# HGRN heads as two streams: projections of the next two heads issued inside the chains of the first two

## Chip, cores and metric

The kernel runs on all 8 cores of one Trainium2 chip. Each core runs the same program on its own part of the batch: one of the 8 prompts (2048 tokens) and 16 of the 128 one-token samples. There is no exchange between cores. The metric is the time on the device of the slowest core, in microseconds (us). Five engines work on a core, each through its own instructions in program order: TensorE (PE, matmuls), VectorE (DVE), ScalarE (ACT), GpSimd (POOL, which here issues the weight loads) and SyncE (SP, which issues the other DMAs).

## The reference, cut to what matters

The model has two layers. The change lies in layer 1, `layer_c`: an input projection of 1024 columns into 16 heads of 128 for `q`, `fx`, `v` and `gate`, a recurrence with a forget gate (HGRN2), and an output projection.

```python
u = rmsnorm(h, norm_w) @ w_in
q, fx, v, gate = jnp.split(u, [HK_C, 2 * HK_C, 2 * HK_C + D_C], axis=-1)
g = jnp.logaddexp(jnp.log(lb), jnp.log1p(-lb) + jax.nn.log_sigmoid(fx))
k = (1.0 - lb) * jax.nn.sigmoid(-fx)
o, new_c = hgrn2_scan(q * (DK_C ** -0.5), k, v, g, s_c)
o = o * lax.rsqrt(jnp.mean(o * o, axis=-1, keepdims=True) + EPS)
o = o.reshape(Bsz, L, D_C) * c_norm_w * jax.nn.silu(gate)
h = h + o @ w_out
# hgrn2_scan, per chunk: bcum = cumsum(g)
#   o = (q * exp(bcum)) @ S + tril((q * exp(bcum)) @ (k * exp(-bcum)).T) @ v
#   S = exp(b_last) * S + (k * exp(b_last - bcum)).T @ v
```

The last three comment lines give the recurrence in short.

## The kernel before, in words

A core keeps activations feature-major: 128 features on the partitions, tokens along the free dimension. It goes over its 2048 prompt tokens in two passes of 1024 (`TH`). The first pass carries the 16 samples as 16 more columns (`NCOL` = 1040); the second has 1024 columns.

Layer 1 takes the 16 heads in four groups of four (`h4`). A group loads four weight blocks of 512 columns (`wv`, `wq`, `wf`, `wg`) on POOL's queue into a pool of five buffers. It projects `v` for all four heads with tokens on the partitions (`vtm`, 64 matmuls of 512 columns). Then the four heads run as Python generators, `head_gen`, through `run_streams`. That function only sets the order in which instructions are written: two heads at a time, the second one step behind the first, one step of each in turn. When the two are through, the next two begin. Each head has one of two sets of buffers (`sets[i % 2]`).

The steps of a head are, with a `yield` after each: the projection of `f` (16 matmuls, a Sigmoid on ACT into `c_sg`); the projection of `q` (a copy into `c_qraw`); the projection of the gate (a Silu into `c_sgate`); the logarithm (`c_g`), `k` (`c_sg`, a DVE tensor_scalar, the first DVE work of a head) and the running sum (`c_B`); the sums at chunk ends (`c_sc`); `qt`; `kt`. Then, for each half of four chunks: the matmuls of `kt` with `qt`, masked on DVE into `c_At`, and the transpose of `kt`, copied by ACT into `c_ktm`; the matmuls of `ktm` with `v`, copied by ACT into `c_kv`; twelve small DVE operations on the state (`c_Sbf`, `Sc`); the output matmuls, copied by ACT into `c_g`. In the first pass the 16 samples follow (`hgrn_samples`). A head ends with its norm (Square, matmul with ones, Ln, Exp) and two wide DVE products, the last with `c_sgate` into `mixT`. After groups 1 and 3 `out_proj` multiplies `mixT` with half of the output weights.

A semaphore wait is written ahead of an instruction wherever a buffer that it reads or writes was last used by another engine. The 8 PSUM banks are taken in turn.

Of the kernel before, what the change touches and what calls it, by code (L numbers as in the profile page):

```python
# [6 lines left out]
F32, BF16 = mybir.dt.float32, mybir.dt.bfloat16  # L7
# [5 lines left out]
TH = 1024  # L13
# [126 lines left out]
def build_program():  # L140
# [17 lines left out]
    with ExitStack() as es:  # L158
# [666 lines left out]
        def layer1(ps_i, ncols):  # L825
# [4 lines left out]
            with ExitStack() as esl:  # L830
# [6 lines left out]
                for i in range(nsets):  # L837
                    sets.append(dict(
                        sg=mk("c_sg", [128, NCOL], stack=esl), gg=mk("c_g", [128, NCOL], stack=esl), Bc=mk("c_B", [128, NCOL], stack=esl),
                        qsc=mk("c_qsc", [128, NS], stack=esl), qraw=mk("c_qraw", [128, NCOL], BF16, stack=esl),  # L840
                        sgate=mk("c_sgate", [128, NCOL], BF16, stack=esl), qt=mk("c_qt", [128, TH], BF16, stack=esl),
                        kt=mk("c_kt", [128, TH], BF16, stack=esl),
                        AtA=mk("c_At", [128, HC, 128], BF16, stack=esl), ktmA=mk("c_ktm", [128, HC, 128], BF16, stack=esl),
                        kvA=mk("c_kv", [128, HC, 128], F32, stack=esl), SbfA=mk("c_Sbf", [128, HC, 128], BF16, nb=HC, stack=esl),
                        sc1=mk("c_sc", [128, 16], stack=esl), sc2=mk("c_sc2", [128, 24], stack=esl), sce=mk("c_sce", [128, 24], stack=esl)))
                def head_gen(h, fc, wq, wf, wg, Bs):
                    sg, gg, Bc, qsc, qt, kt = Bs["sg"], Bs["gg"], Bs["Bc"], Bs["qsc"], Bs["qt"], Bs["kt"]
                    qraw, sgate = Bs["qraw"], Bs["sgate"]
# [6 lines left out]
                    qscale = float(128 ** -0.5)  # L855

# [46 lines left out]
                    yield  # L903
# [47 lines left out]
                    tt(mixT.ap[:, h % 8, 0:n], oT.ap[:, 0:n], sgate.ap[:, 0:n], ALU.mult, [oT.b, sgate.b], [mixT.b[h % 8]])  # L951
                    yield

                for h4 in range(4):
# [14 lines left out]
                    run_streams([head_gen(4 * h4 + i, i * 128, wq, wf, wg, sets[i % nsets]) for i in range(4)], skew=SKEW_H, max_active=nsets)  # L969
# [13 lines left out]
        def hgrn_samples(h, fc, sg, gg, qsc, vs, oT, hsb):  # L983
# [5 lines left out]
            tp(pb[0:16, 0:128], sg.ap[:, sl], identF.ap[:], [sg.b, identF.b], [pbb], True)  # L989
# [185 lines left out]
```

How the kernel before makes its waits and increments, by code:

```python
    def _wait(self, e, ev):  # L54
        key, h, v = ev
        if self.known[e].get(key, 0) >= v:
            return
        self.eng[e].wait_ge(h, v)
        self.known[e][key] = v
        self.nwait += 1
# [22 lines left out]
    def op(self, e, fn, reads=(), writes=(), inc=True):  # L83
        self._deps(e, reads, writes)
        inst = fn()
        if inc:
            self.cnt[e] += 1
            assert self.cnt[e] < 60000
            inst.then_inc(self.sem[e], 1)
            ev = (e, self.sem[e], self.cnt[e])
        else:
            ev = (e, self.sem[e], self.cnt[e] + 1)
        self._post(ev, reads, writes)
        return inst
# [1 line left out]
    def dma(self, q, out, in_, reads=(), writes=()):  # L96
        self._deps(q, reads, writes)
        i = self.ridx[q] % self.RQ[q]
        self.ridx[q] += 1
        if self.rcnt[q][i] > 0:
            self._wait(q, (f"dma_{q}{i}", self.ring[q][i], self.rcnt[q][i]))
        self.rcnt[q][i] += 16
        assert self.rcnt[q][i] < 60000
        inst = self.eng[q].dma_start(out=out, in_=in_)
        inst.then_inc(self.ring[q][i], 16)
        ev = (f"dma_{q}{i}", self.ring[q][i], self.rcnt[q][i])
        self._post(ev, reads, writes)
```

## Time and profile before

| what | value |
|---|---|
| median of 3 runs | 3308.59 us (3307.31 to 3450.33) |
| the profiled execution: its time, and the span of its slowest core | 3307.83 us, 3306.8 us |
| spans of all 8 cores | 3295.5 to 3306.8 us |
| busy share of PE, DVE, ACT | 56%, 48%, 44% |
| mean granted clock of TensorE, slowest core | 0.721 |

The highest of the three runs lay in a disturbed state of the chip. No engine is busy for much more than half of the span, so a view of totals doesn't name the bound; the timeline of one group of heads does. Times in rows are counted from the start of the span. A row of a timeline merges instructions that follow each other; the number behind `x` is how many. "PEclk" is the granted clock of TensorE: 1.00 is 2.4 GHz, 0.50 is 1.2 GHz.

### The profile page before, as it was taken

The page shows a single profiled execution, that of the slowest core. Times are in us where ns is not written, and L with a number is a line of the kernel's source. Part 1 is how long each engine was busy: PE and PEld are TensorE (multiplying, and loading weights), DVE is VectorE, ACT ScalarE, POOL GpSimd, SP SyncE. Part 2 cuts the span into 40 slices and gives each one's busy share as a digit, 9 for nine tenths or more (in the row PEclk, how much of TensorE's full clock was granted, in tenths as well). Part 3 has the DMA queues.
Part 4 walks back from the last instruction along what each step waited for, and adds up shares of the span by engine and source line. Part 5 has one row for each costly group of instructions (what it writes and reads, how often), then busy time and mean ns, then how long its engine had stood idle before and what let it go on. Part 6 is the DMA issues. An engine that isn't in the chain of part 4 may idle for free.

```text
span 3306.8 us, 34167 instructions; the slowest of 8 cores (3295.5 to 3306.8 us)
## 1 busy us (share of the span) xinstructions
PE 1839.9 (56%) x9897; PEld 925.0 (28%) x10054; DVE 1578.6 (48%) x2897; ACT 1440.0 (44%) x2444; POOL 77.8 (2%) x97
## 2 busy tenths in 40 slices
PE   3557665315744545645437554756568554846574
PEld 2223333112322222322223321322233222323232
DVE  1554545555455355453563345363543546364543
ACT  1445344442355553455552345434433544354422
POOL 1000000000000000000000000000000000000000
PEclk9778767557866766767558677867678776867686
DMA  6006021244414233252132400603033122221202
GB/s 122 0 1 87 4 39 26 53 132 108 71 28 88 51 75 79 27 89 64 51 58 45 128 1 0 89 1 51 7 52 51 12 40 39 39 31 21 32 13 74
DMA packets 188093, 163.62 MB, mean 49 GB/s; under 512 B 9043, under 2 KB 178271, under 8 KB 187590
## 3 DMA queue, kind: packets, MB, share of 16 engines
q0 software_dynamic: 87408, 84.97, 18.8%
q1 hardware_dynamic: 100502, 76.44, 8.0%
q8 instruction: 86, 1.41, 0.2%
q14 instruction: 97, 0.79, 0.1%
HBM read 210.89 MB, written 35.80 MB: 75 GB/s over the span
## 4 chain that ended last, share of the span: by engine, by line
PE 42%; DVE 27%; ACT 15%; issue 10%; DMA 4%; DVEq 1%; ACTq 0%; another core or an unknown queue 0%; SPq 0%; POOL 0%; POOLq 0%
PE pb L189 40%; PE pb L192 3%; ACT L169 3%; DVE Sc L186 2%; DVE c_Sbf L182 2%; DVE Sc L182 2%; DVE c_B L882 1%; DVE c_g L178 1%; DMA xin<-xp 1%; DVE xnT L186 1%; DVE Wt L178 1%; DVE yy L178 1%; DVEq L58 1%; ACT c_B L169 1%; ACT rr L169 1%
## 5 line engine op out<-in xcount | busy, mean ns | idle before, releaser
L189 PE MATMUL pb<-xnT,wb 128*128 128x512 bf16 (+1 forms) x3606 | 724.7, 351 | 67.0 <-ACT xnT L172 21.0
L189 PEld LDWEIGHTS pb<-xnT,wb 128*128 128x128 bf16 x3680 | 321.0, 100 | 467.2 <-issue 150.9
L169 ACT ACT_TABLE_LOAD x193 | 247.6, 1283 | 321.2 <-PE pb L189 279.1
L189 PE MATMUL pb<-mixT,wb 128*128 128x512 bf16 (+1 forms) x1254 | 239.8, 348 | 10.6 <-DVE mixT L178 8.5
L189 PE MATMUL pb<-wb,xnT 128*128 128x512 bf16 (+1 forms) x805 | 231.0, 446 | 20.1 <-DVE xnT L186 14.0
L183 DVE TENSOR_SCALAR c_sg<-c_sg,dv 128x1040 f32<-128x1040 f32 (+1 forms) x32 | 26.2, 817 | 358.7 <-ACT c_g L169 358.7
L189 PE MATMUL pb<-c_qt,c_kt 128*128 128x128 bf16 x256 | 39.0, 306 | 255.1 <-ACT c_B L169 199.6
L178 DVE TENSOR_TENSOR hT<-hT,pb 128x512 f32<-128x512 f32 x160 | 93.5, 585 | 154.5 <-PE pb L189 148.9
L189 PEld LDWEIGHTS pb<-mixT,wb 128*128 128x128 bf16 x1280 | 109.8, 100 | 141.4 <-issue 28.0
L189 PEld LDWEIGHTS pb<-wb,xnT 128*128 128x128 bf16 (+1 forms) x816 | 89.4, 111 | 154.5 <-issue 89.9
L189 PE MATMUL pb<-c_qt,c_Sbf 128*128 128x128 bf16 x256 | 68.3, 282 | 110.9 <-DVE c_Sbf L182 110.9
L169 ACT ACTIVATE c_sg<-pb 128x512 f32<-128x512 f32 x160 | 82.3, 515 | 72.2 <-PE pb L189 51.8
L172 ACT COPY c_g<-pb 128x512 f32<-128x512 f32 x64 | 37.5, 586 | 160.6 <-PE pb L189 160.6
L172 ACT CAST vtm<-pb 128x512 bf16<-128x512 f32 x64 | 37.5, 586 | 158.9 <-PE pb L189 158.9
L186 DVE SCALAR_TENSOR_TENSOR Sc<-c_kv,c_sce,Sc 128x128 f32<-128x128 f32 x256 | 90.0, 352 | 27.2 <-DVE Sc L182 0.2
L189 PEld LDWEIGHTS pb<-c_qt,c_kt 128*128 128x128 bf16 x256 | 25.4, 135 | 263.2 <-issue 263.2
L189 PE MATMUL pb<-ax,dgA 128*128 128x512 bf16 x123 | 39.4, 470 | 104.5 <-DVE tailA L175 62.7
L178 DVE TENSOR_TENSOR plesg<-plesg,pb 128x512 f32<-128x512 f32 (+1 forms) x80 | 46.7, 583 | 93.5 <-PE pb L189 80.8
L169 ACT ACTIVATE c_B<-c_g 128x1024 f32<-128x1024 f32 x64 | 67.2, 1050 | 47.5 <-DVE c_sc L175 47.4
L182 DVE TENSOR_SCALAR Sc<-Sc,c_sce 128x128 f32<-128x128 f32 x256 | 73.4, 287 | 28.6 <-DVE c_Sbf L182 1.4
L192 PE MATMUL pb<-identB,ynb 128*128 128x128 bf16 x128 | 17.8, 288 | 119.4 <-DVE ynb L182 113.4
L169 ACT ACTIVATE plesg<-pb 128x512 f32<-128x512 f32 (+1 forms) x80 | 41.2, 514 | 96.5 <-PE pb L189 70.3
(256 smaller groups left out, 3428.7 us busy)
## 6 DMA issues: line engine op xcount, KB each, us to landing
wb<-c_w_in POOLq DMA_DIRECT2D x32, 1024.0 KB, 14.2
wb<-ab_w_in POOLq DMA_DIRECT2D x22, 1024.0 KB, 14.3
xin<-xp SPq DMA_DIRECT2D x4, 2048.0 KB, 10.7
wb<-ab_w_out POOLq DMA_DIRECT2D x8, 1024.0 KB, 18.0
wb<-ple_gate POOLq DMA_DIRECT2D x8, 1024.0 KB, 10.6
bss<-s_S SPq DMA_DIRECT2D x8, 1024.0 KB, 5.1
hs_S0a<-sc SPq DMA_DIRECT2D x16, 512.0 KB
hs_S0b<-sc SPq DMA_DIRECT2D x16, 512.0 KB, 8.2
```

What stands on the lines that cost most here:

```text
L58: self.eng[e].wait_ge(h, v)
L169: return C.op("act", lambda: S_.activation(out=out, in_=in_, func=func, **kw), R, W)
L172: return C.op("act", lambda: S_.copy(out=out, in_=in_), R, W)
L178: return C.op("dve", lambda: V.tensor_tensor(out=out, in0=in0, in1=in1, op=op), R, W)
L182: return C.op("dve", lambda: V.tensor_scalar(out=out, in0=in0, scalar1=s1, scalar2=None, op0=op0), R, W)
L183: return C.op("dve", lambda: V.tensor_scalar(out=out, in0=in0, scalar1=s1, scalar2=s2, op0=op0, op1=op1), R, W)
L186: return C.op("dve", lambda: V.scalar_tensor_tensor(out=out, in0=in0, scalar=scalar, in1=in1, op0=op0, op1=op1), R, W)
L189: return C.op("pe", lambda: nc.tensor.matmul(out, lhsT=lhsT, rhs=rhs, start=start, stop=stop), R, W, inc=True)
L192: return C.op("pe", lambda: nc.tensor.transpose(out, in_, ident), R, W, inc=True)
L882: C.op("dve", lambda: V.tensor_tensor_scan(out=Bc.ap[:, 0:TH], data0=onesF.ap[:, 0:1].to_broadcast([128, TH]), data1=gg.ap[:, 0:TH], initi ...
```

## The change

`head_gen` is cut in two. `proj_gen` holds the projections of `f` and `q`, with a `yield` after each tile of columns. `chain_gen` holds the rest, and the projection of the gate now stands at its end, behind the norm; the product with `sgate` is made tile by tile. `drive_group` sets the order of a group: the projections of heads 0 and 1; then the chains of 0 and 1 in equal step; from the step on in which both have written `kt`, one tile of the projections of heads 2 and 3 after each step of the two chains; at last the chains of 2 and 3, one step apart, with nothing between them. Since `c_sg` and `c_qraw` are now written early for the next heads, the norm uses other buffers (`c_B`, `c_kt`), and in the first pass DVE copies the samples' 16 columns aside (`ksS`, `qscC`).

```diff
-                def head_gen(h, fc, wq, wf, wg, Bs):
+                def proj_gen(h, fc, wq, wf, Bs):
+                    for (t0, tn) in tiles_of(ncols):
+                        pb, pbb = bank()
+                        for kc in range(8):
+                            mm(pb[:, 0:tn], wf[0][:, kc, fc:fc + 128], xnT.ap[:, kc, t0:t0 + tn], kc == 0, kc == 7, [wf[1], xnT.b[kc]], [pbb], True)
+                        act(sg.ap[:, t0:t0 + tn], pb[:, 0:tn], AF.Sigmoid, [pbb], [sg.b])
+                        yield
...
+                def chain_gen(h, fc, wg, Bs):
-                    o2 = sg
+                    o2 = Bc
+                    osq = kt
...
                     ts(sg.ap[:, 0:n], sg.ap[:, 0:n], nomc, omc, ALU.mult, ALU.add, [sg.b, dv.b], [sg.b])
+                    if has_s:
+                        vcopy(ksS.ap[:], sg.ap[:, TH:TH + NS], [sg.b], [ksS.b])
+                        vcopy(qscC.ap[:], qsc.ap[:], [qsc.b], [qscC.b])
...
-                    yield
+                    yield "KT"
...
-                    tt(mixT.ap[:, h % 8, 0:n], oT.ap[:, 0:n], sgate.ap[:, 0:n], ALU.mult, [oT.b, sgate.b], [mixT.b[h % 8]])
+                    yield
+                    def ev_g(pb, pbb, t0, tn):
+                        act(sgate.ap[:, t0:t0 + tn], pb[:, 0:tn], AF.Silu, [pbb], [sgate.b])
+                        tt(mixT.ap[:, h % 8, t0:t0 + tn], oT.ap[:, t0:t0 + tn], sgate.ap[:, t0:t0 + tn], ALU.mult, [oT.b, sgate.b], [mixT.b[h % 8]])
+                    proj_fm(wg[0], wg[1], fc, xnT.ap, xnT.b, ncols, ev_g)
...
+                def drive_group(P, Cg):
+                    run_streams([P[0], P[1]], skew=1)
+                    active = [Cg[0], Cg[1]]
...
+                    while active or extra:
+                        for g_ in list(active):
...
+                                if next(g_) == "KT":
+                                    kt_seen += 1
...
+                        if not started and (kt_seen >= 2 or not active):
+                            extra = [P[2], P[3]]
+                            started = True
+                        for g_ in list(extra):
...
+                                next(g_)
...
+                    run_streams([Cg[2], Cg[3]], skew=1)
...
-                    run_streams([head_gen(4 * h4 + i, i * 128, wq, wf, wg, sets[i % nsets]) for i in range(4)], skew=SKEW_H, max_active=nsets)
+                    drive_group([proj_gen(4 * h4 + i, i * 128, wq, wf, sets[i % 2]) for i in range(4)],
+                                [chain_gen(4 * h4 + i, i * 128, wg, sets[i % 2]) for i in range(4)])
```

What it does to the order of instructions is shown at three places. The first is TensorE in the second pass, from the last projections of heads 0 and 1 of a group to their first state matmuls (`wb` are weight buffers, `identB` marks the transposes). Before:

```order
L189 MATMUL pb<-xnT,wb_2 128x512 x16
L189 MATMUL pb<-xnT,wb_4 128x512 x16
L189 MATMUL pb<-c_qt,c_kt 128x128 x4
L192 MATMUL pb<-identB,c_kt 128x128 x4
L189 MATMUL pb<-vtm,c_ktm 128x128 x4
L189 MATMUL pb<-c_qt,c_kt 128x128 x4
L192 MATMUL pb<-identB,c_kt 128x128 x4
L189 MATMUL pb<-vtm,c_ktm 128x128 x4
L189 MATMUL pb<-c_At,vtm 128x128
L189 MATMUL pb<-c_qt,c_Sbf 128x128
```

The same place after the change:

```order
L189 MATMUL pb<-xnT,wb_2 128x512 x24
L189 MATMUL pb<-xnT,wb_3 128x512 x16
L189 MATMUL pb<-c_qt,c_kt 128x128 x4
L192 MATMUL pb<-identB,c_kt 128x128 x4
L189 MATMUL pb<-c_qt,c_kt 128x128 x4
L192 MATMUL pb<-identB,c_kt 128x128 x4
L189 MATMUL pb<-xnT,wb_3 128x512 x16
L189 MATMUL pb<-vtm,c_ktm 128x128 x8
L189 MATMUL pb<-xnT,wb_2 128x512 x32
L189 MATMUL pb<-c_At,vtm 128x128
L189 MATMUL pb<-c_qt,c_Sbf 128x128
```

Of the 64 projection matmuls of heads 2 and 3, 16 now stand ahead of the first matmuls of the chains, 16 between the transposes and the matmuls with `v`, and 32 ahead of the output matmuls.

The second place is TensorE in the first pass, after the output matmuls of the first half of heads 0 and 1; this is after the change:

```order
L189 MATMUL pb<-c_qt,c_Sbf 128x128
L189 MATMUL pb<-xnT,wb_2 128x512 x16
L189 MATMUL pb<-c_qt,c_kt 128x128 x4
L192 MATMUL pb<-identB,c_kt 128x128 x4
L189 MATMUL pb<-c_qt,c_kt 128x128 x4
L192 MATMUL pb<-identB,c_kt 128x128 x4
L189 MATMUL pb<-xnT,wb_2 128x16 x16
L189 MATMUL pb<-vtm,c_ktm 128x128 x8
```

In the first pass a projection has three tiles (the third is the 16 samples), so the last wide tiles of `q` come one step later, between the first half's output and the second half's first matmuls.

The third place is ACT in the second pass, where heads 0 and 1 of a group end. Before:

```order
L172 COPY c_g<-pb 128x512
L169 ACTIVATE c_qraw<-c_g 128x1024
L169 ACTIVATE c_sg<-pb 128x512 x2
L172 COPY c_g<-pb 128x512
L169 ACTIVATE c_sg<-c_sg 128x1024
L169 ACTIVATE c_qraw<-c_g 128x1024
L169 ACTIVATE c_sg<-pb 128x512 x2
L169 ACTIVATE c_sg<-c_sg 128x1024
L169 ACTIVATE c_sg<-pb 128x512 x2
```

After the change:

```order
L172 COPY c_g<-pb 128x512 x2
L169 ACTIVATE c_kt<-c_g 128x1024
L169 ACTIVATE c_B<-pb 128x512 x2
L169 ACTIVATE c_kt<-c_g 128x1024
L169 ACTIVATE c_B<-pb 128x512 x2
L169 ACTIVATE c_B<-c_B 128x1024 x2
L169 ACTIVATE c_sgate<-pb 128x512 x4
L169 ACTIVATE c_g<-c_sg,dv 128x1024 x2
```

Both output copies now stand ahead of both norms, and the gate's four Silus stand between the norms and the logarithms of heads 2 and 3.

## Rows read from the trace of the kernel before

**Rows 1.** The page: engines' busy time, and shares of the chain that ended last.

```profile
PE 1839.9 (56%) x9897; PEld 925.0 (28%) x10054; DVE 1578.6 (48%) x2897; ACT 1440.0 (44%) x2444; POOL 77.8 (2%) x97
...
PE 42%; DVE 27%; ACT 15%; issue 10%; DMA 4%; DVEq 1%; ACTq 0%; another core or an unknown queue 0%; SPq 0%; POOL 0%; POOLq 0%
```

**Rows 2.** Windows, second pass: length, busy PE, PEld, DVE, ACT, POOL, PEclk, DMA.

```profile
2549.70:2570.50 20.80, 20.69 (x95) 9.30 (x95) 0.00 (x0) 11.69 (x16) 0.88 (x1) 1.00 0.36 50
2570.50:2613.90 43.40, 12.51 (x84) 7.93 (x85) 33.90 (x78) 20.37 (x29) 0.00 (x0) 0.54 0.00 1
2613.90:2636.80 22.90, 22.79 (x95) 9.80 (x95) 3.35 (x3) 13.22 (x18) 1.75 (x2) 0.91 0.03 1
```

**Rows 3.** Timeline of DVE, heads 0 and 1 of that group: start, length, what.

```profile
2570.51 0.81 DVE L183 TENSOR_SCALAR c_sg<-c_sg,dv 128x1024 f32<-128x1024 f32 x1 [35.43 <-ACT c_g L169]
...
2587.59 1.23 DVE L178 TENSOR_TENSOR c_kt<-c_sg,c_B 128x1024 bf16<-128x1024 f32 x1 [0.96 <-ACT c_B L169]
...
2590.26 0.28 DVE L182 TENSOR_SCALAR c_Sbf<-Sc,c_sce 128x128 bf16<-128x128 f32 x1
...
2599.96 1.31 DVE L178 TENSOR_TENSOR c_At<-pb,mle 128x512 bf16<-128x512 f32 x2
...
2610.48 0.35 DVE L186 SCALAR_TENSOR_TENSOR Sc<-c_kv,c_sce,Sc 128x128 f32<-128x128 f32 x1
...
2636.83 0.81 DVE L183 TENSOR_SCALAR c_sg<-c_sg,dv 128x1024 f32<-128x1024 f32 x1 [17.88 <-ACT c_g L169]
```

**Rows 4.** Timeline of ACT in the same stretch.

```profile
2567.86 1.28 ACT L169 ACT_TABLE_LOAD   x1
2569.16 1.24 ACT L169 ACTIVATE c_g<-c_sg,dv 128x1024 f32<-128x1024 f32 x1
...
2587.39 0.58 ACT L172 COPY c_kv<-pb 128x512 f32<-128x512 f32 x1
...
2611.92 1.05 ACT L169 ACTIVATE c_qraw<-c_g 128x1024 bf16<-128x1024 f32 x1
2613.79 1.29 ACT L169 ACTIVATE c_sg<-pb 128x512 f32<-128x512 f32 x2 [0.82 <-PE pb L189]
2615.17 1.06 ACT L169 ACTIVATE c_sg<-c_sg 128x1024 f32<-128x1024 f32 x1
```

**Rows 5.** Timeline of PE: projections and the next group's `v`.

```profile
2549.68 20.88 PE L189 MATMUL pb<-xnT,wb 128*128 128x512 bf16 x94
...
2588.96 0.58 PE L189 MATMUL pb<-c_qt,c_kt 128*128 128x128 bf16 x4 [1.70 <-DVE c_kt L178]
...
2613.92 22.97 PE L189 MATMUL pb<-xnT,wb 128*128 128x512 bf16 x94
2680.30 15.31 PE L189 MATMUL pb<-wb,xnT 128*128 128x512 bf16 x63
2695.44 4.91 PE L189 MATMUL pb<-xnT,wb 128*128 128x512 bf16 x22
```

**Rows 6.** Windows in which PEclk falls (the first) and rises.

```profile
2573.00:2574.00 1.00, 0.00 (x0) 0.00 (x0) 0.79 (x3) 0.98 (x1) 0.00 (x0) 0.88 0.00 0
...
2618.00:2619.00 1.00, 1.00 (x5) 0.39 (x4) 0.94 (x1) 0.99 (x2) 0.00 (x0) 0.93 0.03 8
...
2682.50:2683.00 0.50, 0.50 (x3) 0.22 (x2) 0.29 (x1) 0.11 (x1) 0.00 (x0) 0.51 0.00 0
```

**Rows 7.** Timelines of the first pass: DVE, then PE.

```profile
971.04 0.35 DVE L186 SCALAR_TENSOR_TENSOR Sc<-c_kv,c_sce,Sc 128x128 f32<-128x128 f32 x1
...
1023.35 0.82 DVE L183 TENSOR_SCALAR c_sg<-c_sg,dv 128x1040 f32<-128x1040 f32 x1 [18.38 <-ACT c_g L169]
...
1063.56 0.35 DVE L186 SCALAR_TENSOR_TENSOR Sc<-c_kv,c_sce,Sc 128x128 f32<-128x128 f32 x1
...
1092.21 17.55 PE L189 MATMUL pb<-wb,xnT 128*128 128x512 bf16 x70
```

**Rows 8.** Waits of the second pass: who waited for whom, in total, times, longest.

```profile
PE pb L189 <- DVE mixT L178: 4.0, 2, 2.0
```

More of the change, by code:

```diff
@@ L845, in layer1 @@
                         sc1=mk("c_sc", [128, 16], stack=esl), sc2=mk("c_sc2", [128, 24], stack=esl), sce=mk("c_sce", [128, 24], stack=esl)))
-                def head_gen(h, fc, wq, wf, wg, Bs):
+                qscale = float(128 ** -0.5)
+                def proj_gen(h, fc, wq, wf, Bs):
+                    sg, qsc, qraw = Bs["sg"], Bs["qsc"], Bs["qraw"]
+                    for (t0, tn) in tiles_of(ncols):
[4 more added lines that the diff above has]
+                        yield
+                    for (t0, tn) in tiles_of(ncols):
+                        pb, pbb = bank()
+                        for kc in range(8):
+                            mm(pb[:, 0:tn], wq[0][:, kc, fc:fc + 128], xnT.ap[:, kc, t0:t0 + tn], kc == 0, kc == 7, [wq[1], xnT.b[kc]], [pbb], True)
+                        if t0 < TH:
+                            acopy(qraw.ap[:, t0:t0 + tn], pb[:, 0:tn], [pbb], [qraw.b])
+                        else:
+                            C.op("act", lambda: S_.mul(out=qsc.ap[:, 0:tn], in_=pb[:, 0:tn], mul=qscale), [pbb], [qsc.b])
+                        yield
+                def chain_gen(h, fc, wg, Bs):
                     sg, gg, Bc, qsc, qt, kt = Bs["sg"], Bs["gg"], Bs["Bc"], Bs["qsc"], Bs["qt"], Bs["kt"]
-                    qraw, sgate = Bs["qraw"], Bs["sgate"]
+                    qraw, sgate, ksS, qscC = Bs["qraw"], Bs["sgate"], Bs["ksS"], Bs["qscC"]
                     AtA, ktmA, kvA, SbfA, sc1, sc2, sce = Bs["AtA"], Bs["ktmA"], Bs["kvA"], Bs["SbfA"], Bs["sc1"], Bs["sc2"], Bs["sce"]
                     oT = gg
-                    o2 = sg
+                    o2 = Bc
+                    osq = kt
                     lbc = dv.ap[:, 16 + h:17 + h]
@@ L940, in head_gen @@
                     if has_s:
-                        hgrn_samples(h, fc, sg, gg, qsc, vs, oT, hsb)
+                        hgrn_samples(h, fc, ksS, gg, qscC, vs, oT, hsb)
                         yield
-                    act(qraw.ap[:, 0:n], oT.ap[:, 0:n], AF.Square, [oT.b], [qraw.b])
+                    act(osq.ap[:, 0:n], oT.ap[:, 0:n], AF.Square, [oT.b], [osq.b])
                     for (t0, tn) in tiles_of(ncols):
                         pb, pbb = bank()
-                        mm(pb[:, 0:tn], onesB.ap[:], qraw.ap[:, t0:t0 + tn], True, True, [onesB.b, qraw.b], [pbb], True)
+                        mm(pb[:, 0:tn], onesB.ap[:], osq.ap[:, t0:t0 + tn], True, True, [onesB.b, osq.b], [pbb], True)
                         act(o2.ap[:, t0:t0 + tn], pb[:, 0:tn], AF.Ln, [pbb], [o2.b], scale=1.0 / 128.0, bias=EPS)
@@ L950, in head_gen @@
                     stt(oT.ap[:, 0:n], oT.ap[:, 0:n], vcol("c_norm_w", h), o2.ap[:, 0:n], ALU.mult, ALU.mult, [oT.b, o2.b, vt.b], [oT.b])
-                    tt(mixT.ap[:, h % 8, 0:n], oT.ap[:, 0:n], sgate.ap[:, 0:n], ALU.mult, [oT.b, sgate.b], [mixT.b[h % 8]])
                     yield
+                    def ev_g(pb, pbb, t0, tn):
+                        act(sgate.ap[:, t0:t0 + tn], pb[:, 0:tn], AF.Silu, [pbb], [sgate.b])
+                        tt(mixT.ap[:, h % 8, t0:t0 + tn], oT.ap[:, t0:t0 + tn], sgate.ap[:, t0:t0 + tn], ALU.mult, [oT.b, sgate.b], [mixT.b[h % 8]])
+                    proj_fm(wg[0], wg[1], fc, xnT.ap, xnT.b, ncols, ev_g)
+                    yield
+                def drive_group(P, Cg):
+                    run_streams([P[0], P[1]], skew=1)
+                    active = [Cg[0], Cg[1]]
+                    extra = []
+                    started = False
+                    kt_seen = 0
+                    while active or extra:
+                        for g_ in list(active):
+                            try:
+                                if next(g_) == "KT":
+                                    kt_seen += 1
+                            except StopIteration:
+                                active.remove(g_)
+                        if not started and (kt_seen >= 2 or not active):
+                            extra = [P[2], P[3]]
+                            started = True
+                        for g_ in list(extra):
+                            try:
+                                next(g_)
+                            except StopIteration:
+                                extra.remove(g_)
+                    run_streams([Cg[2], Cg[3]], skew=1)
                 for h4 in range(4):
@@ L988, in hgrn_samples @@
             pb, pbb = bank()
[L989 removed]
+            tp(pb[0:16, 0:128], ksS.ap[:], identF.ap[:], [ksS.b, identF.b], [pbb], True)
             vcopy(ktmS.ap[:], pb[0:16, 0:128], [pbb], [ktmS.b])
```

21 lines of the change are left out of this document (3 added, 18 removed).

## Prediction

> **What bounds the kernel now.** I read the page first: no engine is busy for even 60% of the span, and the chain that ended last is shared by PE (42%), DVE (27%) and ACT (15%) [rows 1]. So the bound changes from stage to stage, and I went to the windows of one group of heads in the second pass. The reader should see two kinds of stretch that take turns [rows 2]. For 20.8 us PE is busy without a gap at full clock, with DVE idle: the projections of two heads. Then for 43.4 us DVE is busy 33.9 and PE 12.5, at a granted clock of 0.54: the two chains. The timeline of DVE shows that the chain stretch is DVE's nearly throughout. From its first operation at 2570.51 to its last state operation, which ends at 2610.83, are 40.3 us, and its 24 state operations of a half (2590.26 to 2599.96) follow each other at 0.40 us [rows 3]. The busy sum leaves out the 0.1 us between them. So PE has room beside the chains, but little can be taken from the chains themselves; what can be saved is projection time during which DVE waits. DVE's wait ends with ACT's logarithm [rows 3, 4].
>
> **The change, part by part.** A pair of heads has 96 wide projection matmuls, at 20.8/96 = 0.217 us each at full clock. The change hides 64 of a group's 192 under a chain (13.9 us at most); the gate's 64 remain exposed, but at the end of a chain. I follow a group from `v` to the next `v`. Only these pieces change; the second pair's chains keep the old order and their 40.3 us.
>
> (a) From the end of `v` to DVE's first operation: 20.8 us now [rows 3, 5]. After the change: 64 matmuls, 13.9; the last copy, 0.8; table load and logarithm, 2.65 (2567.86 to 2570.51, rows 4). That is 17.35, so -3.5.
>
> (b) The first chains, up to the state operations. Now DVE ends the second `kt` at 2588.82 and starts on the state at 2590.26, 19.75 us after its first operation [rows 3]. After the change the same operations, less one mask that moves behind them, bring the second `kt` to 17.3. Its matmuls and transposes on PE (0.14 us later, about 1.0 long, rows 5) end at 18.3. Now comes the new thing: PE works in program order, and 16 matmuls of the next heads' `f` stand ahead of the `ktm`-`v` matmuls, on whose copy `c_kv` DVE's state operations wait. (The first 16 follow the last `q` directly, while DVE starts the chains; PE would idle there, so they cost nothing.) Sixteen matmuls take 3.5 us at full clock and 6.9 at half. PE has been idle for over 10 us before, and the clock falls within some 3 us of the last projection [rows 6]. It rises 2.4 us (2680.30 to 2682.7) to 4.2 us (2613.92 to about 2618.1) after dense work begins [rows 5, 6], which costs half of that time; I take 1.7, so 5.2 us. Behind the 5.2 ACT must first take the Sigmoid of the second tile (0.6), then the `kv` copy (0.6, rows 4); with 0.4 between engines DVE starts on the state at 25.1. That is +5.3 (3.6 to 7.0). The 32 `q` matmuls that follow have 9.7 us of state operations as cover and cost nothing at full clock. The evacuations are 6 us of ACT, which has them to spare (20.4 busy of 43.4, rows 2).
>
> (c) Equal step. Now one head's second half is prepared while the other's state runs, and at 2599.96 both masks follow at once: 1.2 us between the two halves' state operations [rows 3]. In equal step both heads' second halves start only behind the second head's last `c_Sbf`: matmuls, transposes, a copy, matmuls, a copy. By the durations in rows 4 and 5 this takes about 2.9: +1.7.
>
> (d) First pass only. The wide `q` tiles stand in just this gap (the second place shown above): 16 matmuls again, with PE nearly idle before, of which all but 0.2 is exposed: +5.0 (3.3 to 6.7). Two copies of 16 columns per head on DVE: eight in a group, at 0.25 (an estimate below the 0.40 of a state operation): +2.0.
>
> (e) From the last state operation of the first pair to DVE's first of the second: 2610.83 to 2636.83, 26.0 us [rows 3]. After the change, in the second pass: head 1's output copy (0.25), a table load, since Sigmoid was loaded in between (1.3; bounds 0 and 1.3), the two norms one behind the other (Square to the end of Ln 3.15 for the first, Square and the ones-matmuls 2.05 for the second, rows 4), so PE starts on the gate at 6.7. Its 32 matmuls take 6.9 and again 1.7 for the clock; the last Silu 0.8, table load and logarithm 2.65: 18.7, or -7.3. In the first pass the interval is 971.39 to 1023.35, 52.0 us [rows 7]. The samples stay; now the next matmuls start 28.3 us behind the last state operation (1063.91 to 1092.21, rows 7). In equal step the first head's norm no longer runs inside the second head's samples, but these start earlier on ACT; I put the gate 0.9 later (between -2 and +3), at 29.2. With 8.6, 0.5 for the 16-column tiles, 0.3 and 2.65 this gives 41.3: -10.7.
>
> Of the table load, the row shows 1.28 us, and the logarithm starts 1.30 behind its start [rows 4]. The Trainium skill (ScalarE: Activation LUTs, What ACT_TABLE_LOAD costs) puts a switch at about 2.66 us with a drain. By that, an estimate, the one added load of each of eight groups would cost 11 us more; by the row the drain isn't there.
>
> (f) The end of a group. Now the next `v` starts on PE 3.1 us after the last state operation (as the projections do at 2613.92, rows 3 and 5), in the first pass 28.3. After the change the gate of both heads stands between: +8.6, in the first pass +9.1. In its favour (g): `v` then starts at full clock, 13.9 instead of 15.1 (2680.30 to 2695.44, rows 5), and 15.6 for 72 matmuls instead of 17.5 [rows 7]: -1.3 and -1.9. (h) Ahead of `out_proj`, four times in all, PE now waits 2.0 us for `mixT` [rows 8]. The last product comes about 6 us later than now, but `out_proj` starts 8.6 later, so some 0.6 of wait is left: -1.5 each.
>
> DMAs: the order of the weight loads and of the samples' loads is unchanged, and buffers of `wq` and `wf` come free earlier. PE doesn't wait for weights inside a group of these rows, so nothing there.
>
> The sum, for a group: second pass -3.5 +5.3 +1.7 -7.3 +8.6 -1.3 = +3.5; first pass -3.5 +5.3 +1.7 +5.0 +2.0 -10.7 +9.1 -1.9 = +7.0. Four groups each: +14 and +28, less 6 for (h): +36 us. The profiled execution took 3307.8 us, which is the median (3308.6) within a microsecond; so 3344 us, 1.1% slower, inside the 2% about which a measurement of this kernel can tell from no change.
>
> **The rivals.** *Nothing is delayed.* If the matmuls in (b) and (d) fell into time in which DVE had work, 5.3 x 8 + 5.0 x 4 = 62 us less: 3282, 0.8% faster. For it speaks how idle PE is [rows 2]; against it the order on PE, and that at that point DVE has one mask left to do. The Trainium skill (Perfetto Trace Analysis, Optimization Strategy) says that where the most-contended engine changes over time, interleaving the regimes may improve performance; here that would be this case. Even then the gate's tail keeps most of the gain.
>
> *The clock stays low in the first chains* (the other side). The new matmuls come in runs of 16, 16 and 32 between waits. If they don't bring the clock up, `f` costs 1.7 more in eight groups and the `q` tiles of the first pass 1.7 more in four. In the second pass 32 `q` matmuls take 13.9 us; DVE's state operations cover 9.7, and head 1's output matmuls and the second half come 4 us late, four times. Together 14 + 7 + 16 = 37: 3381, 2.2% slower. It decides from about 1.2 us per run on average above my 5.2. Against it: both dense starts in the rows brought the clock up [rows 6]. For it: the stretch as it is runs at 0.54 [rows 2]. The Trainium skill (Perfetto Trace Analysis, Matmul Optimizations) advises matmuls back to back in batches for the sake of the clock, which speaks against this change. Should the gates' 16 tails also stay low (13.9 instead of 8.6), it would be 85 more.
>
> *The change does more than it says*: 2% faster would need 102 us less than my sum, more than (b), (c) and (d) together (84). I see no source.
>
> **How the numbers follow.** My forecast 0.66, with its own range of 3305 to 3375 (the clock's share in (b), (d), (e) and (f), the table load, the samples). Nothing delayed 0.12, the clock low 0.18, over 2% faster 0.04. The range over all is 3275 to 3400. Slower by over 2% (above 3375): the clock rival and a little of my own upper end, 0.21. Faster by over 2% (below 3242): 0.04. Within: 0.75.
>
> **What would show it.** In the profile after: the first pair's DVE stretch from its first operation to the last state operation about 47 us in the second pass and 53 in the first, the second pair's 40 to 41; a gap of some 6 us on DVE ahead of the first `c_Sbf` that PE's matmuls of `xnT` end; 18.7 and 41 us from there to the next first operation; `v` 11.7 and 37 us behind the last state operation; some 185 table loads for 193. If the gap on DVE is missing, the first rival holds; if the windows of the first chains show 0.50 throughout, the second. I'd be wrong by most if the gate's 32 matmuls took 14 us instead of 8.6, or if they started earlier than the norms let them by my count.

## Result and the profile after

The median of nine runs is 3348.04 us, against 3309.94 us for the kernel before on the same chips: the ratio is 1.0113 [1.01, 1.0127]. The change makes the kernel about 1.1% slower. (Of the kernel with the gate moved behind, told of last, some runs were disturbed; there the profiled execution is given beside the median.)

The profiled execution has a span of 3346.7 us. The page of the kernel after, its busy time, the chain that ended last, and two of its groups, as they answer to [rows 1]:

```profile
PE 1869.6 (56%) x10054; PEld 916.9 (27%) x10054; DVE 1590.9 (48%) x2977; ACT 1419.8 (42%) x2436; POOL 77.7 (2%) x97
...
PE 42%; DVE 27%; ACT 16%; issue 10%; DMA 4%; DVEq 1%; ACTq 0%; SPq 0%; POOL 0%; POOLq 0%
...
L169 ACT ACT_TABLE_LOAD x185 | 237.4, 1283 | 321.5 <-PE pb L189 280.6
L189 PE MATMUL pb<-mixT,wb 128*128 128x512 bf16 (+1 forms) x1280 | 239.6, 346 | 15.8 <-DVE mixT L178 15.8
```

The totals hardly differ; as before, only a view of one group tells more. The windows of the same group of the second pass as in [rows 2], from the end of `v` to DVE's first operation, then the chains of heads 0 and 1, then on to the first operation of heads 2 and 3:

```profile
2581.83:2599.20 17.37, 17.37 (x81) 7.73 (x79) 0.00 (x1) 9.23 (x13) 0.87 (x1) 1.00 0.43 61
2599.20:2643.31 44.11, 20.23 (x129) 10.71 (x128) 32.32 (x76) 17.45 (x28) 1.75 (x2) 0.69 0.29 41
2643.31:2662.36 19.05, 10.86 (x36) 3.99 (x36) 5.16 (x6) 14.07 (x18) 0.00 (x0) 0.72 0.10 16
```

Projections now run inside the chains: PE is busy for 20.23 us there, where it was for 12.51 in the 43.4 us of [rows 2], at a granted clock of 0.69 for 0.54. But the stretch from DVE's first operation to the last state operation has grown from 40.3 to 44.1 us. The timeline of DVE shows where, in the second pass and, first, in the first pass (answers to [rows 3, 7]):

```profile
954.42 0.35 DVE L186 SCALAR_TENSOR_TENSOR Sc<-c_kv,c_sce,Sc 128x128 f32<-128x128 f32 x1 [5.58 <-ACT c_kv L172]
...
969.11 1.29 DVE L178 TENSOR_TENSOR c_At<-pb,mle 128x512 bf16<-128x512 f32 x2 [5.76 <-PE pb L192]
...
2599.20 0.81 DVE L183 TENSOR_SCALAR c_sg<-c_sg,dv 128x1024 f32<-128x1024 f32 x1 [32.12 <-ACT c_g L169]
...
2614.63 1.22 DVE L178 TENSOR_TENSOR c_kt<-c_sg,c_B 128x1024 bf16<-128x1024 f32 x1 [0.17 <-ACT c_B L169]
...
2617.41 0.28 DVE L182 TENSOR_SCALAR c_Sbf<-Sc,c_sce 128x128 bf16<-128x128 f32 x1
...
2623.32 0.35 DVE L186 SCALAR_TENSOR_TENSOR Sc<-c_kv,c_sce,Sc 128x128 f32<-128x128 f32 x1 [5.25 <-ACT c_kv L172]
...
2632.48 1.28 DVE L178 TENSOR_TENSOR c_At<-pb,mle 128x512 bf16<-128x512 f32 x2
...
2642.96 0.35 DVE L186 SCALAR_TENSOR_TENSOR Sc<-c_kv,c_sce,Sc 128x128 f32<-128x128 f32 x1
...
2662.36 0.81 DVE L183 TENSOR_SCALAR c_sg<-c_sg,dv 128x1024 f32<-128x1024 f32 x1 [1.80 <-ACT c_g L169]
```

DVE waits 5.25 us for `c_kv` in the middle of its chain; in the first pass 5.58 and, a second time, 5.76 for the matmuls of the second half. What PE did meanwhile (answers to [rows 5]; the first row is of the first pass, the last stands ahead of `out_proj`):

```profile
962.77 6.01 PE L189 MATMUL pb<-xnT,wb 128*128 128x512 bf16 x16
...
2614.71 0.59 PE L189 MATMUL pb<-c_qt,c_kt 128*128 128x128 bf16 x4 [15.45 <-ACT c_B L169]
...
2616.91 5.00 PE L189 MATMUL pb<-xnT,wb 128*128 128x512 bf16 x16
2621.75 0.61 PE L189 MATMUL pb<-vtm,c_ktm 128*128 128x128 bf16 x8
2622.20 7.07 PE L189 MATMUL pb<-xnT,wb 128*128 128x512 bf16 x32
...
2631.61 0.38 PE L189 MATMUL pb<-c_qt,c_kt 128*128 128x128 bf16 x4
...
2649.85 9.04 PE L189 MATMUL pb<-xnT,wb 128*128 128x512 bf16 x32
...
2866.13 4.09 PE L189 MATMUL pb<-mixT,wb 128*128 128x512 bf16 x12 [3.54 <-DVE mixT L178]
```

The 16 `f` matmuls stand between the transposes and the `ktm`-`v` matmuls and take 5.00 us; the 16 `q` matmuls of the first pass take 6.01 in the other gap; 32 `q` matmuls under the state operations take 7.07 and nobody waits for them. The gate is the 9.04 us at the end. Ahead of the first matmuls of `kt` with `qt`, 2.2 us before the `f` matmuls begin, PE had stood idle for 15.45 us.

### The profile page after: what moved, and what is told of

The parts are those of the page before. It is cut to its first block, busy times and chain, and to the rows that moved or that the text cites. A ratio compares the mean times of both kernels' runs of the same rounds, so it can differ in the third digit from the quotient of the medians.

```text
span 3346.7 us, 34582 instructions; the slowest of 8 cores (3334.7 to 3346.7 us)
## 1 busy us (share of the span) xinstructions
PE 1869.6 (56%) x10054; PEld 916.9 (27%) x10054; DVE 1590.9 (48%) x2977; ACT 1419.8 (42%) x2436; POOL 77.7 (2%) x97
## 4 chain that ended last, share of the span: by engine, by line
PE 42%; DVE 27%; ACT 16%; issue 10%; DMA 4%; DVEq 1%; ACTq 0%; SPq 0%; POOL 0%; POOLq 0%
PE pb L189 39%; ACT L169 3%; PE pb L192 3%; DVE Sc L186 2%; DVE c_Sbf L182 2%; DVE Sc L182 2%; DVE c_B L887 1%; ACT c_B L169 1%; ACT hs_S0b L169 1%; DVE c_g L178 1%; ACT hs_S0a L169 1%; DVE xnT L186 1%; DMA xin<-xp 1%; DVE Wt L178 1%; DVE mixT L178 1%
## 5 line engine op out<-in xcount | busy, mean ns | idle before, releaser
L189 PE MATMUL pb<-xnT,wb 128*128 128x512 bf16 (+1 forms) x3680 | 770.7, 363 | 60.2 <-ACT xnT L172 19.6
L189 PEld LDWEIGHTS pb<-xnT,wb 128*128 128x128 bf16 x3680 | 329.3, 103 | 488.4 <-issue 197.4
L169 ACT ACT_TABLE_LOAD x185 | 237.4, 1283 | 321.5 <-PE pb L189 280.6
L189 PE MATMUL pb<-mixT,wb 128*128 128x512 bf16 (+1 forms) x1280 | 239.6, 346 | 15.8 <-DVE mixT L178 15.8
L178 DVE TENSOR_TENSOR mixT<-c_g,c_sgate 128x512 bf16<-128x512 f32 (+1 forms) x80 | 46.9, 589 | 97.2 <-ACT c_sgate L169 96.9
L182 DVE TENSOR_SCALAR Sc<-Sc,c_sce 128x128 f32<-128x128 f32 x256 | 74.9, 293 | 28.7 <-DVE c_Sbf L182 1.6
L182 DVE TENSOR_SCALAR c_Sbf<-Sc,c_sce 128x128 bf16<-128x128 f32 x256 | 73.9, 289 | 21.7 <-DVE Sc L186 1.4
```

The lines of the kernel that those rows point to most:

```text
L178: return C.op("dve", lambda: V.tensor_tensor(out=out, in0=in0, in1=in1, op=op), R, W)
L182: return C.op("dve", lambda: V.tensor_scalar(out=out, in0=in0, scalar1=s1, scalar2=None, op0=op0), R, W)
L189: return C.op("pe", lambda: nc.tensor.matmul(out, lhsT=lhsT, rhs=rhs, start=start, stop=stop), R, W, inc=True)
```

## The experiments

**Theory:** the overlap itself saves time, but some of the moved matmuls stand, in PE's program order, ahead of small matmuls that DVE waits for, and the gate stands where nothing covers it. Put elsewhere, the same matmuls cost nothing. **Rivals:** the chains are slowed by sharing PE and ACT at all, wherever the tiles stand; ACT has no room for the gate earlier; the chain's equal step or the lower clock is what costs.

All stretches below are worked out as in the rows above: from the end of `v` to DVE's first operation, to the end of the last state operation, to the first operation of the second pair, and so on, summed over the four groups of a pass (first pass / second pass, us).

| stretch | before | after | tiles moved | no overlap | gate first | both |
|---|---|---|---|---|---|---|
| `v` end to first operation | 87 / 83 | 72 / 70 | 72 / 70 | 72 / 70 | 72 / 70 | 72 / 70 |
| chains of heads 0, 1 | 162 / 161 | 208 / 177 | 167 / 163 | 164 / 160 | 207 / 179 | 167 / 162 |
| to the second pair's first operation | 209 / 103 | 171 / 76 | 172 / 75 | 218 / 126 | 147 / 56 | 147 / 55 |
| chains of heads 2, 3 | 162 / 162 | 165 / 162 | 165 / 162 | 165 / 162 | 165 / 162 | 165 / 162 |
| to the next `v` or `out_proj` | 113 / 12 | 152 / 45 | 151 / 48 | 151 / 46 | 113 / 12 | 113 / 12 |

**1. The same tiles at other places.** After the 4th step (both `kt` written) one tile of each head as before, the rest behind the `ktm`-`v` matmuls of either half.

```diff
-                        if not started and (kt_seen >= 2 or not active):
-                            extra = [P[2], P[3]]
...
+                    plan = {4: 1, 6: nt - 1, 7: 1, 10: nt - 1}
...
+                        for _k in range(plan.get(step, 0)):
+                            next(P[2])
+                            next(P[3])
```

> The changed kernel, with the same tiles at other places: one f tile per head behind kt as before, none between the transposes and the ktm-v matmuls, the rest of f and the first q tile behind the kv copies of the first half, the rest of q behind the kv copies of the second half. Theory (the first chains are stretched because f and q matmuls stand on TensorE in front of matmuls that VectorE waits for): the first chains fall from 44.3 us (second pass) and 52.0 (first pass) to 41 to 42 and 42 to 43, that is some 3 x 4 + 10 x 4 = 52 us less, 3296 us, ratio to before 0.996. Rival (the stretch comes from ScalarE's Sigmoids, their table load and the copies that stand in front of the kv copy): nothing or little moves, 3335 to 3348, first chains still 44 or more.

Measured: 3294.22 us, 0.9945 [0.9929, 0.9961]. The timeline of PE, then of DVE, of this kernel at the same place:

```profile
2581.84 1.07 PE L189 MATMUL pb<-vtm,c_ktm 128*128 128x128 bf16 x8 [0.43 <-ACT c_ktm L172]
2582.70 8.90 PE L189 MATMUL pb<-xnT,wb 128*128 128x512 bf16 x31
```

```profile
2583.28 0.35 DVE L186 SCALAR_TENSOR_TENSOR Sc<-c_kv,c_sce,Sc 128x128 f32<-128x128 f32 x1 [0.92 <-ACT c_kv L172]
...
2592.83 1.29 DVE L178 TENSOR_TENSOR c_At<-pb,mle 128x512 bf16<-128x512 f32 x2 [0.68 <-PE pb L192]
```

DVE's wait falls from 5.25 to 0.92 us and the first chains are within 1.4 us a group of before. The same work, in the same step, shares PE and ACT with the chains: sharing is not what costs, the place is. The equal step is still in it, so it too costs little: 1.4 us a group at the most.

**2. No overlap.** The projections of heads 2 and 3 run between the two pairs; all else is as in the change.

```diff
+                    run_streams([P[2], P[3]], skew=1)
                     run_streams([Cg[2], Cg[3]], skew=1)
```

> The changed kernel without its overlap: the projections of heads 2 and 3 run between the first chains and the second ones. Theory (the overlap hides 13.9 us of matmuls per group and pays 3.9 us in the second pass and 10.9 in the first for it): first chains at 40 to 41 in both passes, 13.6 us more from their last state operation to the next first operation; second pass +9.7 a group, first pass +3.2, together +52 us, 3400, ratio 1.028. Rival (the overlap is worth nothing, all loss is elsewhere): 3340 to 3355.

Measured: 3387.12 us, 1.0228 [1.0212, 1.0244], 13 us under the theory's figure and far above the rival's. The overlap as the change made it is worth 39 us (3387 less 3348), and 93 with the tiles well placed (less 3294). Without overlap the first chains are within 0.6 us a group of before.

**3. The gate first.** Its projection stands at the second step of the chain, behind the running sum, and one product makes all columns.

```diff
                     yield
...
+                    proj_fm(wg[0], wg[1], fc, xnT.ap, xnT.b, ncols, ev_g)
                     B3 = Bc.ap[:, 0:TH].rearrange("p (j t) -> p j t", t=128)
...
-                    yield
...
-                    proj_fm(wg[0], wg[1], fc, xnT.ap, xnT.b, ncols, ev_g)
+                    tt(mixT.ap[:, h % 8, 0:n], oT.ap[:, 0:n], sgate.ap[:, 0:n], ALU.mult, [oT.b, sgate.b], [mixT.b[h % 8]])
```

> The changed kernel with the gate's projection moved from the end of a chain to its beginning (behind the running sum, where TensorE would idle until kt); the last product is one wide operation again. Theory (the gate's matmuls at the end of a chain are exposed on TensorE): from the last state operation to the next first operation 10.6 us in the second pass (19.0 with the change) and 34 in the first (42.7), v 3.1 and 28.3 us behind the last state operation (11.1 and 38.0); about 8.4 + 8.0 - 1.3 = 15 us a group, 121 in all: 3227, ratio 0.976. Rival (ScalarE has no room for the Silus and two table loads at the beginning): the chains grow by 2 to 4 us each, and 3260 to 3290 is left.

Measured: 3242.41 us, 0.9788 [0.9771, 0.9806]. Both tails fall back (152 to 113 and 45 to 12, 171 to 147 and 76 to 56), and the chains keep their length: the gate runs in PE's 15 us of idle time at a chain's start, of which 8.90 us are left in the second pass. The rows are of PE, ahead of the first matmuls of a chain, and of DVE, at the end of the same two heads:

```profile
2555.35 0.58 PE L189 MATMUL pb<-c_qt,c_kt 128*128 128x128 bf16 x4 [8.90 <-ACT c_B L169]
```

```profile
2592.81 1.28 DVE L186 SCALAR_TENSOR_TENSOR c_g<-c_g,vt,c_B 128x1024 f32<-128x1024 f32 x1 [9.03 <-ACT c_B L169]
...
2597.86 0.81 DVE L183 TENSOR_SCALAR c_sg<-c_sg,dv 128x1024 f32<-128x1024 f32 x1
```

The rival (no room on ACT) falls. The result is 15 us short of the forecast, and what is short lies on the way to the second pair: it takes 13.9 and 36.8 us a group, for 10.6 and 34 forecast. DVE's last products of heads 0 and 1, two a head, stand ahead of the second pair's first operation in DVE's order, and in the second pass they run without a gap from 2592.81 to 2597.86, 5 us that the forecast doesn't mention. The tails fell by more than forecast.

**4. Both.** The edits of 1 and 3 together.

> Both edits at once: tiles moved and gate first. Theory: the two gains add, 52 + 121 us less than the change: 3175, ratio 0.960. If they interact (the Silus and the moved evacuations meet on ScalarE), 3200 to 3230.

Measured: 3189.73 us, 0.9628 [0.9607, 0.9649]. The two gains of 53.8 and 105.6 us add up to 159.4; the gain measured is 158.3. So they add, and the 15 us that are short of the forecast are those of experiment 3.

**5. All tiles in one go.** To test the theory with a larger dose: all `f` and `q` tiles of heads 2 and 3 at the place of the first one.

```diff
-                            extra = [P[2], P[3]]
...
+                            for _ in range(2 * len(tiles_of(ncols))):
+                                next(P[2])
+                                next(P[3])
```

> The changed kernel with one edit: all f and q tiles of heads 2 and 3 are issued in one go at the place where the first pair of them stands now, ahead of the first products of kt with qt of heads 0 and 1. Nothing is added or left out. Theory (a chain waits for whatever stands ahead of its products in PE's queue): 64 matmuls of 0.216 us, 13.8 us (second pass), and some 2 us more with the small tiles of the first pass stand there, so DVE's stretch of the first pair becomes about 53 us in the second pass (44.1 now) and 56 to 58 in the first (52.0 now), about +9 and +5 per group, four groups each: 3390 to 3410 us. Rival (it is the sharing of PE or ACT with the chains that costs, wherever the tiles stand, or a denser run lifts the clock): 3335 to 3360 us.

Measured: 3328.0 us, 1.0055 [1.0035, 1.0076]. I had expected it slower than the change, and it is faster, below the rival's range too: as I applied it, the theory fell. The timelines of PE, ACT and DVE of this kernel (first pass at 949 and 956, second pass at 2566 to 2606):

```profile
949.49 6.87 PE L189 MATMUL pb<-xnT,wb 128*128 128x512 bf16 x32 [10.62 <-ACT c_sg L169]
...
2566.32 27.79 PE L189 MATMUL pb<-xnT,wb 128*128 128x512 bf16 x128
2601.08 0.59 PE L189 MATMUL pb<-c_qt,c_kt 128*128 128x128 bf16 x4 [6.97 <-ACT c_sg L169]
```

```profile
2600.34 2.06 ACT L169 ACTIVATE c_sg<-pb 128x512 f32<-128x512 f32 x4
2602.27 2.09 ACT L172 CAST c_qraw<-pb 128x512 bf16<-128x512 f32 x4
2604.17 1.17 ACT L172 COPY c_ktm<-pb 128x512 bf16<-128x512 bf16 x2
```

```profile
956.76 1.29 DVE L178 TENSOR_TENSOR c_At<-pb,mle 128x512 bf16<-128x512 f32 x2 [8.00 <-PE pb L192]
...
2597.74 1.22 DVE L178 TENSOR_TENSOR c_kt<-c_sg,c_B 128x1024 bf16<-128x1024 f32 x1
...
2606.43 0.35 DVE L186 SCALAR_TENSOR_TENSOR Sc<-c_kv,c_sce,Sc 128x128 f32<-128x128 f32 x1 [2.41 <-ACT c_kv L172]
```

In the second pass PE made 128 matmuls without a break, 64 of heads 0 and 1 and 64 of heads 2 and 3, while DVE was at the first steps of the chain, and then stood 7 us (from 2594.1 to 2601.1). The eight tiles were parked in the eight PSUM buffers until ACT came to them, behind the chain's exponentials. So the chain's own matmuls had to wait for a buffer as well: the first `kt` was there at 2598.96, and they started at 2601.08, when the first Sigmoid had made room. The first chains are 3 us longer than before (43.3 to 43.7 for 40.3), and this cost is ACT's: the wait for that buffer, then 3.8 us of evictions (2600.34 to 2604.17) ahead of the `c_ktm` copies, and a wait of 2.41 on DVE. In the first pass there are twelve tiles. After eight of them PE stood 10.62 us for a buffer, and the last four (16 wide and 16 narrow matmuls, 6.87 us) then lay in front of the chain's matmuls: DVE waited 8.00 us. So what counts is not how much stands ahead in the program, but how much of it, evictions included, is left when the chain's matmuls become ready. The change's second `f` pair was issued one step too late to run in the 15.45 us in which PE had nothing to do.

**6. Eight tiles there, the rest later.** A test of that reading: the first pass keeps eight tiles at that place, and its last four go behind the first half's state operations; the second pass stays as in 5.

```diff
+                        for _ in range({4: 4, 7: 2 * nt - 4}.get(step, 0)):
+                            next(P[2])
+                            next(P[3])
```

> The changed kernel with eight of the f and q tiles of heads 2 and 3 (all of them in the second pass, eight of twelve in the first) at the place where the first pair stood, and the last four of the first pass behind the state operations of the first half. In the run with all twelve in one go, TensorE did the tiles while DVE worked through the first steps of the chain, as far as eight PSUM buffers went, and then stood 10.6 us for an eviction in the first pass, after which the chain's products waited for the last four tiles (DVE 8.0 us). Theory (idle time of PE ahead of the chain's products takes as many tiles as there are PSUM buffers): the first pass loses the four tiles from that place, 4 to 6 us per group, the second pass stays as it was: 3304 to 3314 us. Rival (it is ACT's evictions ahead of the chain's copies that cost, and these stay): 3322 to 3332 us.

Measured: 3313.01 us, 1.0024 [0.9993, 1.0055], as the reading had it. The first chains of the first pass fall from 47 to 48 us to 43.3 to 43.7 in each group, those of the second stay at 43.3 to 43.7. The rival's cause, ACT's evictions, is what is left of the cost in both passes. The timeline of PE in the first pass, where the eight tiles have run behind those of heads 0 and 1, the chain's matmuls follow the wait for a buffer, and the last four tiles come as the state operations run:

```profile
947.13 0.58 PE L189 MATMUL pb<-c_qt,c_kt 128*128 128x128 bf16 x4 [10.63 <-ACT c_sg L169]
...
951.21 6.56 PE L189 MATMUL pb<-xnT,wb 128*128 128x512 bf16 x32
```

**7. The next group's projections under the second chains.** From 4: `f` and `q` of the next group's heads 0 and 1 go under the chains of heads 2 and 3 by the same plan, and `v` behind the first step of the chain. The weight loads of the next group move ahead with them.

```diff
+                    drive_pair(Cg[0:2], P23, v_next)
...
+                        P01 = [proj_gen(4 * h4 + 4 + i, i * 128, wq, wf, sets[i % 2]) for i in (0, 1)]
+                        v_next = v_gen(wv)
+                    drive_pair(Cg[2:4], P01, [])
```

> Starts from the run with both moves (3189.73 us). The f and q projections of the next group's first two heads go under the chains of this group's last two heads, at the same steps as those of heads 2 and 3 go under heads 0 and 1, and the v projection of a group is emitted behind the first step of its first two chains instead of ahead of the f projections. Theory (what stands in PE's queue ahead of the chain's own small products decides, and projections put behind them cost nothing): in three groups of four in each pass the stretch from v to the first operation of DVE, 34.6 us in the second pass and 36.9 in the first, goes, and v of 13.8 to 16 us comes back in front of the gate, of which about 8 to 10 us lie under the first operations of DVE: 24 to 28 us less per group, six groups, so 3020 to 3050 us. Rival (the chains have room on PE for one set of projections but ACT and the clock do not carry a second one): chains 2 and 3 grow by 4 to 11 us per group as in the changed kernel, 3080 to 3120 us.

Measured: 3099.69 us, 0.9365 [0.9349, 0.9381]: faster than both kernels, but 50 us above the upper end of what the theory gave. The second chains did not grow (165 / 162), so the rival's reason is not it. The first ones did, in the three groups of a pass whose `v` and gate now follow the chain's start: from 41 or 42 to between 50 and 55 us, and from 40.5 to between 48 and 52. In the first group of either pass, where `v` runs ahead as before, they kept 42.3 and 40.1. The timelines of ACT and DVE in the last group:

```profile
2835.35 0.59 ACT L172 CAST vtm<-pb 128x512 bf16<-128x512 f32 x1 [1.14 <-PE pb L189]
...
2842.26 0.60 ACT L169 ACTIVATE c_sgate<-pb 128x512 bf16<-128x512 f32 x1 [1.19 <-PE pb L189]
2842.87 1.28 ACT L169 ACT_TABLE_LOAD   x1
2844.17 0.22 ACT L169 ACTIVATE c_sce<-c_sc 128x24 f32<-128x24 f32 x1
```

```profile
2845.51 2.36 DVE L186 SCALAR_TENSOR_TENSOR c_qt<-c_qraw,c_B 128x1024 bf16<-128x1024 bf16 x2 [6.88 <-ACT c_sce L169]
```

It is the same mistake in another queue. The chain's exponentials stand behind the gate's Silus in ACT's order, these wait for the gate on PE, and that waits for `v`. In the first pass DVE's own queue adds a part: its copy `c_vs` of the samples' `v` stands ahead of the chain's operations and waits for PE, 3.72, 7.94 and 3.48 us in the three groups.

**8. The first pair's gate behind.** From 7, the gate tiles of heads 0 and 1 alone move to the 11th and 12th step.

```diff
+                        for _k in range({11: 1, 12: nt - 1}.get(step, 0)):
+                            for p_ in G:
+                                next(p_)
```

> From the run with the next group's projections under the chains (3099.69 us), where the exponentials of the first pair stand in ACT's queue behind four Silu evictions, and these behind v (15.4 us) and the gate (7 us) on PE: DVE waits 6.88 us ahead of its first qt operation there. The edit moves the gate tiles of the first pair alone to the places behind the state operations of the second half of the chain (11th and 12th step). Theory (a place in front of nothing that DVE waits for is free, whichever queue it is): three groups in each pass lose 7 to 9 us, 3045 to 3060 us. Rival (near the end of a chain the gate puts off its tail, as in the changed kernel, where the way from the last state operation to the next pair was 5 us longer than with the gate first): eight pairs times 5 us come back, 3085 to 3100 us.

Measured: 3106.76 us median, 0.9343 [0.9302, 0.9384]; the profiled execution took 3087.86, that of 7 3099.86. The intervals overlap, so the two cannot be told apart with certainty. The profiled time lies in the rival's range, and in the traces both theories are right, each with a smaller size than it gave: the first chains lose 4 to 9 us in six groups, 36 us in all, and the way to the second pair grows by 3 to 4 in all eight, 28 in all. In the first pass the chains lose only 4 to 5 us, and DVE's wait ahead of `c_vs` stays, 3.60, 7.94 and 3.53 us. The longest of the three:

```profile
1301.88 0.68 DVE L175 CAST c_vs<-pb 16x512 bf16<-16x512 f32 x1 [7.94 <-PE pb L189]
```

To move that copy behind the chain's first operations was not tried.

## Why the prediction was right, point by point

The time was forecast at 3344 and is 3348; the forecast case, with the gate's tail and the two gaps, is the one that came. The signs named for it came too: first chains of 44 to 45 us in the second pass and 51 to 52 in the first (47 and 53 forecast), second chains of 40 to 41.5, `v` or `out_proj` 11 and 38 us behind the last state operation (11.7 and 37), 185 table loads. Sums over all groups:

| term | forecast, us | measured, us |
|---|---|---|
| (a) | -28 | -28.7 |
| (b), (c), second pass | +28 | +16.2 |
| (b), (c), (d), first pass, both pairs | +56 | +49.0 |
| (e) | -72.0 | -65.3 |
| (f) | +70.8 | +70.5 |
| (g) | -12.8 | -5.7 |
| (h) | -6 | +7.3 |

The measured terms give +43.3, and +43.9 with 0.6 in the second pair of the second pass; the two spans differ by 39.9. Some 3 of these 4 us lie in (h): the wait grew by 7.3 us, but the four `out_proj` as a whole take 137.7 us for 133.6, some 4 more. The rest I don't place. The sum is as good as it is because errors of both signs met, and that is luck.

- (a) and (f) hold. For (f) 8.6 us were forecast for the gate, and the row shows 9.04 for 32 matmuls.
- (b) was right in its mechanism: the `f` pair took 5.00 us for 5.2, DVE's wait has the place and cause that were named, and moving the tiles took it away (experiment 1). Its size was too large, 5.3 for 3.6 us in the group shown: from DVE's first operation to the first one on `c_kv` are 24.1 us (2599.20 to 2623.32), 20.5 before. The second `kt` was done after 16.7 us (17.3 forecast), and the first `c_Sbf` and `Sc` (at 2617.41) ran ahead of the wait, where the forecast had them behind it. One rise of the clock was read 0.3 us too early in [rows 6]: a mean of 0.51 from 2682.50 to 2683.00 puts it at the end of that window and not at 2682.7; the 1.7 us taken hold even so. The row of before for the first operation on `c_kv`:

```profile
2591.05 0.35 DVE L186 SCALAR_TENSOR_TENSOR Sc<-c_kv,c_sce,Sc 128x128 f32<-128x128 f32 x1
```

- (c) is the step of the second pass that failed. I put 1.7 us on the equal step. But from the first operation on `c_kv` to the end of the last state operation are 20.0 us, 19.8 before: 0.2. The masks of the second half follow the first half's state operations at 2632.48 without a gap. PE had just made the 32 `q` matmuls at a granted clock of 1.00, and took 0.38 us (at 2631.61) for what had taken 0.59. In experiment 2, without these, the same matmuls take 0.63 and the stretch 20.6 us: there the equal step costs 0.8. In experiments 1 and 2, in equal step too, the first chains of the second pass take 39.8 to 40.9 us.
- (d) was there, 5.76 us of DVE's wait against 5.0, and the eight copies cost about 1.4 us for 2.0: twice the 0.7 by which the second pair's chains grew.
- (e) came within a tenth. The gate began 6.5 us behind the last state operation in the second pass (6.7 forecast). The added table load costs what the row of before said. The timeline of ACT of the kernel after, that load and the norm's logarithm behind it:

```profile
2645.37 1.28 ACT L169 ACT_TABLE_LOAD   x1 [0.81 <-PE pb L189]
2646.67 1.29 ACT L169 ACTIVATE c_B<-pb 128x512 f32<-128x512 f32 x2
```

  The logarithm starts 1.30 us after the load starts. The Trainium skill (ScalarE: Activation LUTs, What ACT_TABLE_LOAD costs) puts about 2.66 us on a switch, a load of about 1283 ns and a drain of about 1380; the trace agrees on the load, 1.28 us, and doesn't show the drain.
- (g) came in two groups of four only: of the other two, one starts `v` directly behind `out_proj`, and in the first the norm of the layer sets the pace of `v`.
- (h) has the wrong sign: PE's wait for `mixT` rose from 8.5 to 15.8 us for four `out_proj`. I took the last product to be 6 us later, and the start of `out_proj` 8.6. In the second group of the second pass both came 8.1 later, and PE then reached the wait sooner, since its first `out_proj` matmuls ran at full clock. PE before and after:

```profile
2824.95 3.19 PE L189 MATMUL pb<-mixT,wb 128*128 128x512 bf16 x7
```

```profile
2860.92 1.67 PE L189 MATMUL pb<-mixT,wb 128*128 128x512 bf16 x7
```

  Why the product came so late shows on ACT of the kernel after, at the end of that group:

```profile
2855.99 1.28 ACT L169 ACT_TABLE_LOAD   x1 [2.00 <-PE pb L189]
...
2859.38 1.28 ACT L169 ACT_TABLE_LOAD   x1
2860.68 1.06 ACT L169 ACTIVATE c_B<-c_B 128x1024 f32<-128x1024 f32 x1
2861.75 1.28 ACT L169 ACT_TABLE_LOAD   x1
2863.05 0.60 ACT L169 ACTIVATE c_sgate<-pb 128x512 bf16<-128x512 f32 x1
```

  The exponential of the last head's norm stands between the Silus of the two heads, with a table load on either side, and the first Silu waits for the gate. That order on ACT I had not followed.

Of the rivals, "nothing is delayed" is what experiment 1 built by moving the tiles (3294; 3282 was worked out), so its price was nearly right and its condition was not met by the change. The Trainium skill (Perfetto Trace Analysis, Optimization Strategy) says that interleaving may improve performance where the most-contended engine changes over time; these runs agree as far as the order in the queues is right: 1.0113 as the change has it, 0.9945 with the tiles moved. "The clock stays low" did not happen: the first chains ran at 0.69 and the 32 `q` matmuls at 1.00, though the runs of 16 had it for a part only (0.72 over the 5.00 us of `f`, 0.59 over the 6.01 us of the first pass's `q`). "More than it says" had no source in the change; experiment 3 shows where one was, in the gate.

## What to carry to other kernels

An overlap is worth what the place of each moved instruction in its in-order queue makes of it: put it behind the last small operation that the critical engine waits for, or early enough that the engine's idle time takes it whole, and count the free output buffers and the evictions that this needs (here these alone still cost 3 us a group). Follow every queue through it, since a copy, an eviction or an activation that waits for moved matmuls holds up the chain's own operations behind it as a matmul does. Work that ends a chain and feeds the next stage is exposed: of the gate's 9 us, 5 to 6 ahead of the second pair and 8 to 10 ahead of `v` or `out_proj`, while at the chain's start the same work was free. Here that was twice the gain of placing the tiles.

## What was not expected of the hardware

PE ran ahead as far as the kernel's PSUM buffers went: in experiment 5 the 64 projection matmuls of heads that come later ended 7 us before the chain's next matmuls, 27.79 us of work for 128 without a break at a granted clock of 1.00, and the first pass stopped after eight tiles for 10.62 us. But what had run ahead also held the buffers that the chain needed. And the granted clock over the whole run was higher in the orders with more overlap: its mean on the slowest core was 0.716 in experiment 2, 0.721 before, 0.724 after, 0.736 in experiment 4 and 0.746 in experiment 7.
